# Unsplit f32 products for the own positions' projections, and a state update interleaved with the next chunk's inverse

**Profiler page.** One profiled execution on the slowest core, in us unless ns is written; L12 is line 12 of the kernel. 1 busy time (PEld: TensorE's weight loads), 2 busy tenths in 40 slices (PEclk: granted clock), 3 DMA queues, 4 the chain that ended last, 5 costly groups with the idle time before them and its releaser, 6 DMA issues.

```text
span 1495.0 us, 25771 instructions; the slowest of 8 cores (1473.0 to 1495.0 us)
## 1 busy us (share of the span) xinstructions
PE 1382.1 (92%) x10938; PEld 1126.3 (75%) x10938; DVE 800.7 (54%) x1269; ACT 652.6 (44%) x982; POOL 240.9 (16%) x134
## 2 busy tenths in 40 slices
PE   4999999999999899999999999999779868987997
PEld 3888888888787777887887887777668556765786
DVE  4443444345676843444453355568735263417897
ACT  5232232123476524314422422546434655555786
POOL 1000000000573000000000000134123574640000
PEclk9999999999999999999999999999979787988999
DMA  4433333332522232232222221222113343439896
GB/s 140 115 97 96 99 99 99 99 91 79 162 71 85 73 84 71 71 85 72 71 86 72 72 77 54 83 77 85 57 46 126 114 156 112 144 115 301 288 328 236
DMA packets 47345, 167.76 MB, mean 112 GB/s; under 512 B 5280, under 2 KB 5424, under 8 KB 47232
## 3 DMA queue, kind: packets, MB, share of 16 engines
q1 hardware_dynamic: 45648, 161.04, 35.3%
q0 software_dynamic: 1296, 4.56, 1.1%
q10 hardware_dynamic: 288, 0.52, 0.1%
HBM read 165.58 MB, written 0.52 MB: 111 GB/s over the span
## 4 chain that ended last, share of the span: by engine, by line
PE 81%; DVE 8%; ACT 6%; issue 2%; DMA 1%; POOL 1%; POOLq 0%; SPq 0%; DVEq 0%; ACTq 0%
PE acc L1249 21%; PE acc L1250 20%; PE acc L1251 20%; PE acc L1269 4%; PE acc L1271 3%; PE acc L1270 3%; ACT w_hi L530 2%; PE aux L1406 2%; DVE dn_TTc L1007 1%; DVE w_lo L813 1%; PE aux L1396 1%; PE aux L1448 1%; ACT dn_TT L650 1%; PE aux L1356 1%; PE aux L1299 1%
## 5 line engine op out<-in xcount | busy, mean ns | idle before, releaser
L530 ACT ACTIVATE w_hi<-w_raw 128x1024 fp32r<-128x1024 f32 (+2 forms) x308 | 320.2, 1045 | 655.5 <-PE acc L1251 569.1
L1249 PE MATMUL acc<-xh,w_hi 128*128 128x512 f32 (+2 forms) x1040 | 415.9, 400 | 25.6 <-DVE w_lo L813 13.1
L1250 PE MATMUL acc<-xl,w_hi 128*128 128x512 f32 (+2 forms) x1040 | 404.1, 389 | 0.0
L1251 PE MATMUL acc<-xh,w_lo 128*128 128x512 f32 (+2 forms) x1040 | 403.8, 388 | 0.0
L503 POOL TENSOR_TENSOR w_lo<-w_raw,w_hi 128x1024 fp32r<-128x1024 f32 (+1 forms) x90 | 212.6, 2370 | 1102.9 <-ACT w_hi L530 1102.6
L813 DVE TENSOR_TENSOR w_lo<-w_raw,w_hi 128x1024 fp32r<-128x1024 f32 (+1 forms) x218 | 259.0, 1201 | 67.7 <-ACT w_hi L530 66.5
L1249 PEld LDWEIGHTS acc<-xh,w_hi 128*128 128x128 f32 (+1 forms) x1040 | 198.9, 191 | 72.3 <-issue 19.1
L1250 PEld LDWEIGHTS acc<-xl,w_hi 128*128 128x128 f32 (+1 forms) x1040 | 199.0, 191 | 40.1 <-issue 2.8
L1251 PEld LDWEIGHTS acc<-xh,w_lo 128*128 128x128 f32 (+1 forms) x1040 | 198.6, 191 | 40.6
L1249 PE MATMUL acc<-hh,w_hi 128*128 128x512 f32 x352 | 140.8, 400 | 0.0
L1250 PE MATMUL acc<-hl,w_hi 128*128 128x512 f32 x352 | 138.6, 394 | 0.0
(11 more groups left out here) (287 smaller groups left out, 1696.8 us busy)
## 6 DMA issues: line engine op xcount, KB each, us to landing
w_raw<-in_w_gate SPq DMA_DIRECT2D x44, 512.0 KB, 3.9
w_raw<-in_w_up SPq DMA_DIRECT2D x44, 512.0 KB, 3.9
w_raw<-in_w_gu SPq DMA_DIRECT2D x44, 512.0 KB, 8.3
w_raw<-in_w_mix SPq DMA_DIRECT2D x40, 512.0 KB, 3.8
w_raw<-in_w_down SPq DMA_DIRECT2D x32, 512.0 KB, 4.1
w_raw<-in_w_dn SPq DMA_DIRECT2D x22, 512.0 KB, 12.3
w_raw<-in_w_k SPq DMA_DIRECT2D x16, 512.0 KB, 3.9
w_raw<-in_w_v SPq DMA_DIRECT2D x16, 512.0 KB, 3.8
```

The source lines that it names most:

```text
L530: A(his[b][:, 0:w], raws[r][:, 0:w], ACT.Copy).then_inc(w_hi_done, 1)
L1249: MM(o, hi[:, k, :], a[:, k, part], start=(k == 0), stop=False)
L1250: MM(o, hi[:, k, :], z_[:, k, part], start=False, stop=False)
L1251: last = MM(o, lo[:, k, :], a[:, k, part], start=False, stop=(k == kt - 1))
```

**Timings so far.**

| | us |
|---|---|
| median of 3 runs | 1493.41 (1490.99 to 1496.19) |
| the profiled execution | 1497.13, span of its slowest core (core 2) 1495.0 |
| spans of the eight cores | 1473.0 to 1495.0, granted clock 0.955 to 0.972 |
| busy, core 2 | TensorE 1382.1, VectorE 800.7, ScalarE 652.6, GpSimd 240.9 |

**Reference program.**

```python
h = h + 0.5 * swiglu_ffn(rmsnorm(h), w_gate, w_up, w_down)
proj = rmsnorm(h) @ w_in        # q | k | v | gate | beta | decay | gMLP u | gMLP v | gate A | gate B
q, k, v = silu(causal_conv4(qkv)); q, k = l2norm(q), l2norm(k)
# branch A: gated delta rule, 8 heads of 128, sequential over chunks:
#   (I + strict(beta * k k^T * decay)) [u, w] = [beta v, beta exp(g) k]   (a triangular solve for each chunk)
#   v_new = u - w S ; o = (q k^T * decay) v_new + q_dec S ; S = gl * S + k_dec^T v_new
# branch B: sg = gelu(u) * (W_s layernorm(gelu(v)) + b) over groups of 128 positions ; y_b = sg @ gm_w_o
y_a = (rmsnorm(o) * silu(g_out)) @ dn_w_o
h = h + (sigmoid(gate_a) * y_a + sigmoid(gate_b) * y_b) @ w_out
h = h + 0.5 * swiglu_ffn(rmsnorm(h), w_gate2, w_up2, w_down2)
out = rmsnorm(h)
```

**Patch.** The projections of the own positions (q, gv, gu, go, ga, gb) and y_b take the f32 weight as it was loaded. Their activation is one f32 tile, xn, of the last 131 positions of the normed input (for q the three positions before the own ones are needed by the convolution), or sgf for y_b. Nine buffers instead of three hold such raw weights; six of them lie where the split weights were. The other products stay split.

The list of stages is cut in two, INVERSE and STATE, and the order of places becomes: the inverse of the first chunk, then for each chunk c its state stages laid between the inverse stages of chunk c + 1, then the state stages of the last. The order within a half is new, and no stage crosses from one half to the other. Inverse stages use one PSUM bank of each head group, state stages the other; the inverse's small products lie side by side in that bank. The vf transposes (tv), q k^T and q S become stages of their own.

```diff
+RAW_MID = (0, 1, 2, 11, 12, 13, 14, 15, 16)
+PLAIN = ("q", "gv", "gu", "go", "ga", "gb", "yb")
...
-STAGES = ("G", "tk", "kk", "KS") + tuple(f"{n}{l}" for l in range(1, 5) for n in ("xp", "up")) + (
-    "x5", "u5", "x6", "u6", "TR", "Kv")
-SLOW = {"kk": 2, "KS": 2, "TR": 2, "Kv": 2}
-CHUNK_WEIGHTS = (1.3, 1, 1, 0.8)
+INVERSE = ("G", "kk") + tuple(f"{n}{l}" for l in range(1, 5) for n in ("xp", "up")) + ("x5", "u5", "x6", "u6")
+STATE = ("tk", "KS", "tv", "Rr", "TR", "Kv")
+STATE_LAST = ("tk", "KS", "tv", "qk", "Rr", "qS", "TR", "Kv")
+STATE_BEFORE = {"tk": "G", "KS": "kk", "tv": "xp1", "Rr": "up1", "TR": "up2", "Kv": "up3"}
+def stage_order(chunks):
+    out = [(chunks[0], s) for s in INVERSE]
+    for c in chunks[:-1]:
+        for s in INVERSE:
+            out += [(c, t) for t in STATE if STATE_BEFORE[t] == s] + [(c + 1, s)]
+    return out + [(chunks[-1], s) for s in (STATE_LAST if chunks[-1] == 2 * NCH - 1 else STATE)]
+SLOW = {"kk": 2, "TR": 2, "Kv": 2}
...
-def spread_over(pieces, chunks, stages, chunk_weights):
-    places = [(c, s) for c in chunks for s in STAGES]
-    weights = [w * stages.get(s[:2], 1) for w in chunk_weights for s in STAGES]
+def spread_over(pieces, chunks, slow):
+    places = stage_order(chunks)
+    weights = [slow.get(s, 1) for _c, s in places]
...
@@ scalar: kv_pieces, splits @@
+                        if p:
+                            for k in range(DT):
+                                A(xn[:, k, 0:XN], h[:, k, HALF - XN:HALF], ACT.Copy, scale=vecs[:, V_NM + k:V_NM + k + 1])\
+                                    .then_inc(pr["xn"], 1)
...
+                    if plain(n):
+                        continue
...
@@ tensor @@
+            def query(u):
+                n = u.slots[0]
+                w = raws[raw_of[n]][:, :].rearrange("p (k m) -> p k m", m=P)
+                pe.wait_ge(w_loaded[raw_of[n]], 16 * raw_fills[n])
+                bank_free(u)
+                for k in range(DT):
+                    if u.i == 0:
+                        pe.wait_ge(pr["xn"], k + 1)
+                    last = MM(acc[u.u % NACC][:, 0:XN], w[:, k, :], xn[:, k, 0:XN], start=(k == 0), stop=(k == DT - 1))
+                last.then_inc(acc_done, 1)
+
+            def plain_positions(u, s, a, ready=None):
+                n = u.slots[s]
+                w = raws[raw_of[n]][:, :].rearrange("p (k m) -> p k m", k=KPS)
+                pe.wait_ge(w_loaded[raw_of[n]], 16 * raw_fills[n])
+                if s == 0:
+                    bank_free(u)
+                for j in range(KPS):
+                    k = s * KPS + j
+                    if ready is not None:
+                        pe.wait_ge(*ready(k))
+                    end = s == len(u.slots) - 1 and j == KPS - 1
+                    last = MM(acc[u.u % NACC][:, :], a(k), w[:, j, :], start=k == 0, stop=end)
+                last.then_inc(acc_done if s == len(u.slots) - 1 else w_used, 1)
...
                     if s == "G":
+                        if c:
+                            pe.wait_ge(ds["T6"], dv(c - 1, g))
...
                 elif u.kind in PROJ:
-                    positions(u, s, lambda k: xh[:, k, own_at], lambda k: xl[:, k, own_at])
+                    plain_positions(u, s, lambda k: xn[:, k, TAPS - 1:XN])
                 elif u.kind == "q":
-                    features(u, xh, xl)
+                    query(u)
...
-            for c in range(NCH, 2 * NCH):
-                for s in STAGES:
-                    stage(c, s)
-                    for u, part in fill[c, s]:
-                        if (u, part) != mid[0]:
-                            mid_piece(u, part)
+            for c, s in stage_order(range(NCH, 2 * NCH)):
+                stage(c, s)
+                for u, part in fill[c, s]:
+                    if (u, part) != mid[0]:
+                        mid_piece(u, part)
```

More of the change, by code:

```diff
@@ L157, in build @@
     plan, ffn, kv, mid, tail = make_plan()
-    fill = spread_over([(u, 0) for u in ffn[1]], range(NCH), {}, [1] * NCH)
-    fill.update(spread_over(mid[:-KEPT], range(NCH, 2 * NCH), SLOW, CHUNK_WEIGHTS))
+    fill = spread_over([(u, 0) for u in ffn[1]], range(NCH), {})
+    fill.update(spread_over(mid[:-KEPT], range(NCH, 2 * NCH), SLOW))
     U, kept = plan.at, mid[-KEPT:]
@@ L210, in build, with plain @@
         los += [tail_tile(f"w_lo{s}", f32r) for s in range(SPLIT_RING, SPLIT_RING_E)]
+        raws += [tile(f"w_raw{len(raws) + j}", [P, DT * P], f32, SPLIT_AT + 4 * KB * j) for j in range(2 * SPLIT_RING)]
+        split_home = {0: (11, 14), 1: (12, 15), 2: (13, 16), 3: (17,)}
+        def plain(n):
+            return plan.kts[n][0].kind in PLAIN
+        first_plain = min(n for n in range(len(plan.kts)) if plain(n))
         def raw_buffer(n):
-            return n % RAW_RING if n < first_tail else RAW_TAIL[(n - first_tail) % len(RAW_TAIL)]
+            if n < first_plain:
+                return n % RAW_RING
+            return RAW_MID[(n - first_plain) % len(RAW_MID)] if n < first_tail else RAW_TAIL[(n - first_tail) % len(RAW_TAIL)]
         def split_buffer(n):
             return n % SPLIT_RING if n < first_tail else (n - first_tail + SPLIT_RING) % SPLIT_RING_E
[L218 to L222, removed]
+        raw_of, split_of, raw_fills, raw_after, split_after = [], [], [], [], []
+        seen, user = {}, {}
         for n in range(len(plan.kts)):
-            raw_of.append(ring(n, raw_buffer))
-            split_of.append(ring(n, split_buffer))
-            b = raw_of[n][0]
+            b = raw_buffer(n)
+            raw_of.append(b)
             seen[b] = seen.get(b, 0) + 1
             raw_fills.append(seen[b])
+            raw_after.append(user.get(b))
+            user[b] = n, "raw"
+            split_of.append(None if plain(n) else split_buffer(n))
+            split_after.append([])
+            if not plain(n):
+                for home in split_home[split_of[n]]:
+                    if home in user and user[home] not in split_after[n]:
+                        split_after[n].append(user[home])
+                    user[home] = n, "split"
         GATE_AT = here[0]
@@ L259, in build @@
         feat = [P, DT, OWN]
-        sgh, sgl = tile("sgh", feat, f32r, H_AT + 12 * KB), tile("sgl", feat, f32r, HH_AT + 4 * KB)
+        sgf = tile("sgf", feat, f32, H_AT + 12 * KB)
+        XN = OWN + TAPS - 1
+        xn = tile("xn", [P, DT, XN + 1], f32, GATE_AT + 4 * HALF + 64)
+        q_sq = [tile(f"q_sq{b}", [P, BLK], f32, HL_AT + 8 * KB + 4 * BLK * b) for b in range(NB)]
         fw = tile("fw", own, f32, H_AT)
@@ L274, in build, with heads_of @@
         bank = {(g, n): aux[2 * g + n][:, :].rearrange("p (h i) -> p h i", h=HG) for g in range(2) for n in range(2)}
[L275 to L278, removed]
+        def heads_of(g, at, w):
+            return aux[2 * g + 1][:, at:at + HG * w].rearrange("p (h i) -> p h i", h=HG)
+        bank_x = [heads_of(g, 0, B32) for g in range(2)]
+        bank_u = [heads_of(g, HG * B32, B32) for g in range(2)]
+        bank_t = [heads_of(g, 2 * HG * B32, B32) for g in range(2)]
+        bank_x6 = [heads_of(g, 0, 2 * B32) for g in range(2)]
+        bank_u6 = [heads_of(g, 2 * HG * B32, 2 * B32) for g in range(2)]
         quad = [slice(B32 * b, B32 * b + B32) for b in range(P // B32)]
@@ L282, in sem @@
             return ctx.enter_context(nc.semaphore(name))
-        w_loaded = [sem(f"w_loaded{s}") for s in range(len(RAW_TAIL))]
+        w_loaded = [sem(f"w_loaded{s}") for s in range(len(raws))]
         w_hi_done, w_ready, w_ready_pool, w_used, acc_done = sem("w_hi_done"), sem("w_ready"), sem("w_ready_pool"), sem("w_used"), sem("acc_done")
@@ L344, in bank_read @@
                 return l2["used"], L2_Q + u.i + 1
[L345 removed]
+            return {"hT": pr["hT"], "mix": pr["mix_read"], "sgT": pr["sgf"], "yb": pr["yb"], "ya": tl["ya"],
                     "wo": tl["h2"], "gu2": tl["hid"], "dn2": tl["h3"]}[k], u.i + 1
@@ L382, in by_pool, with hi_done, released @@
         def by_pool(n):
-            return plan.kts[n][0].kind in ("k", "ab", "v", "q", "yb") + PROJ
+            return plan.kts[n][0].kind in ("k", "ab", "v")
         def lo_done(n):
-            return w_ready_pool if by_pool(n) else w_ready, sum(by_pool(m) == by_pool(n) for m in range(n + 1))
+            return w_ready_pool if by_pool(n) else w_ready, sum(by_pool(m) == by_pool(n) for m in range(n + 1) if not plain(m))
+        def hi_done(n):
+            return w_hi_done, sum(not plain(m) for m in range(n + 1))
+        def released(use):
+            n, role = use
+            return slot_used(n) if role == "split" or plain(n) else lo_done(n)
         def slot_used(n):
@@ L515, in _ @@
                         tt(total[:, :], total[:, :], sq[:, :], ALU.add).then_inc(nm["added"], 1)
+            pool.wait_ge(pr["hT"], NB)
+            pool.wait_ge(pr["xn"], DT)
+            pool.dma_start(w_st[:, :], w_s.rearrange("p m t -> p (m t)")).then_inc(rows_in, 16)
```

(72 more changed lines are left out.)

191 lines of the change are left out of this document (91 added, 100 removed).

**Estimate beforehand.** A latency chain was taken as the bound: small inverse products waiting for DVE or ScalarE steps. Savings of 43 us in the second half's chunks and 6 in the first gave 1493 - 49 = 1444 us, range 1415 to 1474.

**Effect.** Change in run time: -1.0%.

| | us |
|---|---|
| before | 1492.2 median (1489.0 to 1496.2) |
| after | 1476.5 median (1475.3 to 1476.6, and one of 1628.0) |
| ratio | 0.990, 95% interval 0.988 to 0.992 |
| spans of the cores after | 1465.8 to 1473.5, granted clock 0.965 to 0.971 |

The execution of 1628.0 us had one die at a granted clock of 0.83 to 0.85; it is left out of the ratio and of all that follows.

The account below looks back on a forecast made before the run.

Parts of the forecast that it names:

- The interleaving would halve the idling and the low clock: Second half's chunks, 1060 to 1355 us: 58 us of TensorE idling and 47 of low clock fall to 50 together.
- Idling of 58 us and 47 us of low clock were added up: Same 295 us stretch: 58 us TensorE idle, plus up to 0.16 x 295 = 47 us from a mean clock of 0.84.
- TensorE's own work +12 us: Second half's plain products: queries save 8 us, f32 blocks add 17 to 25 us, net about +12 us.
- The dropped casts and subtractions: Second half's chunks: 56 ScalarE casts and 56 GpSimd subtractions go, weights pass from DMA straight to TensorE; no separate saving given.
- The first half gives 6 of at most 15 us: From 470 to 930 us TensorE is busy 444.7 of 460 at 0.98; at most 15 us there, 6 counted.
- The tail stays: The kernel's tail was claimed unchanged, adding nothing to the saving.
- The way named for a slower kernel: Second half: DVE's queue and cross-chunk waits keep idling 58 us, clock 0.84; f32 blocks cost 25; about 1510 us, slower 0.06.

**Why the prediction failed.**

**The main cause of the outcome.** Two effects of opposite sign. With the plain products, but the old order of stages, the kernel is 30 us faster than before (1463.7 us against 1493.6 in the same runs); the interleaved order, added to that, makes it 13 us slower (1476.5). The interleaving loses because the pieces of other work (feed-forward tiles in the first half, projections in the second) are spread over all 80 or so places behind a stage, also behind state stages, so that some inverse stages are left bare, with no piece behind them, and TensorE waits 2 to 5 us there for the step of VectorE or ScalarE. In the first half this is shown: with nothing altered but the places, pieces behind inverse stages only, its chunks took 544.0 us instead of 559.0. In the second half, where the pieces were also counted by their measured time, they took 258.6 instead of 279.1, and the whole kernel 1447.4. It is not shown that the interleaved order is worth anything of its own: the old order with plain products and an even spread took 1455.9 us, and its first half's chunks, 9 us longer (552.9), hold 8.2 us of waits behind four inverse stages that it leaves bare.

**The interleaving would halve the idling and the low clock (105 us down to 50 in the second half, and 6 us in the first): the step that failed.** It was argued from the order of the stages without reading the plan of pieces in the diff. In the new plan the second half opens with a bare inverse that has only three pieces of v beside it (before, six of q and the two of hT lay in the first chunk as well); TensorE was busy 36.7 of 55.9 us there at a clock of 0.69. On the slowest core, idling and what the low clock costs TensorE's work together fell from 58 + 36 to 44 + 30 us in the second half's chunks, by 20 and not 55; with the plain products in the old order they fell further, to 35 + 27. With split products the interleaving alone cost 14 us (1507 against 1493.6).

**Idling of 58 us and 47 us of low clock were added up: a term mis-sized.** Time at the low clock in which TensorE idles was counted twice. On the core that the prediction read, the idling is 58 us, but the low clock costs its work only 36 and not 47, so the work at full clock is 200 us and not 190. Counted over the eight cores' traces (busy time, less half of the busy time at the 1.2 GHz level, is the work at full clock; median of the cores), the second half's chunks are:

| kernel | length | work | idle | lost to the clock |
|---|---|---|---|---|
| before | 283.9 | 201 | 56 | 27 |
| after | 273.0 | 206 | 43 | 25 |
| plain products, old order | 265.5 | 208 | 34 | 24 |
| interleaved, pieces behind inverse stages | 257.3 | 209 | 35 | 13 |
| old order, even spread | 254.9 | 209 | 35 | 11 |

(Medians taken column by column need not add up exactly.) The 50 us of loss that the prediction hoped for came true with the pieces well laid (35 + 13), and also in the old order (35 + 11): the spread, not the interleaving, earns it in this stretch.

**TensorE's own work +12 us.** Measured +7 by the distances of the products' starts (0.86 us for 512 columns, 0.22 for 131), so the size was about right.

**The dropped casts and subtractions were named but given no price.** TensorE's own work rises with the plain products, so their whole gain lies elsewhere. Beside the plain products in the old order (1463.7 us), idle subtractions on GpSimd alone cost 6 us, idle casts on ScalarE none, and the whole chain of waits of load, cast, subtraction and product, with six raw buffers instead of nine, 14.5 of the 30 us. The other half was not traced by a run; part of it may be the change's new PSUM banks, with which the inverse's product x6 no longer waits for ScalarE's copy of the vf transposes (in the second half's chunks x6 waited 13.1 us for it before, and 6.3 us for an earlier ScalarE step with the plain products in the old order).

**The first half gives 6 of at most 15 us.** It gave 1 us (560.3 to 559.0), yet 16 with pieces laid behind inverse stages only (544.0, TensorE busy 538.4): the ceiling was about right, and the spread kept the kernel from it.

**The tail stays.** Right: 1495.0 - 1358.5 = 136.5 us before, 1473.5 - 1338.7 = 134.8 after.

The measured 1476.5 us lies 2.5 us above the range. The way named for a slower kernel, idling and low clock unchanged behind cross-chunk waits and VectorE's queue, describes the first 121 us of the second half's chunks (clock 0.69 and 0.76) but not the rest.

**What to carry to other kernels.**

When a latency chain is cut into more stages and independent work is laid between them, count for each stage whether a step must be bridged behind it, and lay the pieces there first. Here the even spread over all places, with costs in made-up units, took 29 us more than pieces behind the inverse stages by their measured time (1476.5 against 1447.4). Change order and filling in separate runs, and give the old order the same good filling before the new one is credited. Work on an engine that looks idle is not always free: price a dropped step by what it shares with the chain, a port or a ring of buffers, and by who waits for it, not by the engine's busy share (here 110 us of GpSimd cost 6 us, and 54 us of ScalarE nothing).

**What the runs showed of the hardware.**

While GpSimd subtracted 128x1024 tiles from SBUF (2.4 us each), VectorE's small products of two SBUF operands took up to 2.44 us instead of 0.28; those with a PSUM operand stayed at 0.29.

```profile
L1039 DVE TENSOR_TENSOR dn_TTc<-dn_TTc,aux 128x128 f32<-128x128 f32 x32 | 9.0, 286 | 23.1 <-PE aux L1406 22.2
```

The Trainium skill, SBUF — State Buffer, section SBUF: two separate sides, says that GpSimd and a VectorE operation with two SBUF inputs share a port pair under an exclusive lock held for a whole instruction, when the GpSimd operation reads SBUF; by that rule a product of 0.28 us waits out a subtraction of 2.4, and the trace agrees. It was expected to cost the chain more than it did: with GpSimd busy 109.8 us on idle subtractions the kernel lost 6 us.

ScalarE carried 54 more casts (145.9 us busy against 91.5 in the second half's chunks) without any loss, although it also makes steps of the chain.
